# Differential heads two slabs later, merged rows transposed inside a slab, stick-breaking sums by heads, and an opening loaded in quarters

### Which function is being tuned?

```python
# first block
z = rms_norm(x, norm_g) @ w_in          # q,k,v of retention and of differential attention, 4 gates
o_r = retention(...); o_r = rms_norm(o_r) * silu(gate_r);  y_r = o_r @ ret_w_o
s = q @ k.T - slope * dist;  p = softmax(s)                # 8 heads, two maps each
o_d = (p[:, 0] - lam * p[:, 1]) @ v;  o_d = rms_norm(o_d) * silu(gate_d);  y_d = o_d @ diff_w_o
m = sigmoid(mg_r) * y_r + sigmoid(mg_d) * y_d              # the merged rows
x = x + m @ w_out
# second block: FFN, convolution, FFN, keys and values, FFN, stick-breaking attention, FFN, norm
z = q @ k.T * scale                                        # 16 heads, causal
weights = exp(log_sigmoid(z) + exclusive_reverse_cumsum(log_sigmoid(-z)))
o = weights @ v
```

### Which lines change?

Four things change. The differential heads start at s = 24 in place of 22, and the transposes of their output move from s = 36 to 38. The second pair of transposes of the merged rows stands between the two token halves of slab 44, not behind the slab, and ScalarE and VectorE take it at s = 44. In the stick-breaking attention the cumulation of a pair is done one head at a time, the first head behind the values product of an earlier pair, and the lists of ScalarE and VectorE are written out in another order. In the opening the left half of x and the first slab are loaded in pieces, alternating, and the second half of the left transposes is done inside slab 0.

```diff
-        DIF0 = 22
+        DIF0 = 24
         ORT = 34
-        ODT = 36
+        ODT = 38
...
+            def first_quarter(kt, landed_):
+                sp_.dma_start(raw[:, 0, kt * CW:(kt + 1) * CW], w_in[kt * P:(kt + 1) * P, W_IN_COLS[0]:W_IN_COLS[0] + CW])\
+                    .then_inc(landed_, 16)
+
+            x_part(slice(0, 2 * P), x_left)
+            first_quarter(0, quarter_landed[0])
+            first_quarter(1, quarter_landed[1])
+            x_part(slice(2 * P, CW), x_mid)
+            first_quarter(2, quarter_landed[2])
+            first_quarter(3, landed[0])
+            square(1, w_in, [(W_IN_COLS[c], half) for c, half in start[1:2]])
+            x_part(slice(CW, D), x_right)
             square(2, w_in, [(W_IN_COLS[c], half) for c, half in start[2:]])
...
-            def slab(k, g, half, Th, Tl, tokens=natural, split=None):
+            def slab(k, g, half, Th, Tl, tokens=natural, split=None, between=None):
...
                 for t in range(TT):
+                    if t == 1 and between:
+                        between()
...
+            def first_turn(kts):
+
+                for kt in kts:
+                    for t in range(TT):
+                        last = nc.tensor.transpose(first_tp[kt][:, t * P:(t + 1) * P], h[:, t, kt * P:(kt + 1) * P],
+                                                   ident[:, :])
+                    last.then_inc(tp_ready if kt % 2 else turned, 1)
+
             pe.wait_ge(x_left, 32)
-            for kt in range(SLAB_K):
-                for t in range(TT):
-                    last = nc.tensor.transpose(first_tp[kt][:, t * P:(t + 1) * P], h[:, t, kt * P:(kt + 1) * P], ident[:, :])
-                last.then_inc(tp_ready if kt % 2 else turned, 1)
-            stay_busy(8)
+            first_turn(range(0, 2))
+            stay_busy(4)
...
+            def merged(half_):
+
+                pe.wait_ge(acc_free, 2 * (WD + half_) + 2)
+                for q in range(2):
+                    kt = 4 * half_ + 2 * q
+                    fill(12 + 2 * half_ + q, of(h), (kt, kt + 1))
+
+            def merged_right():
+                merged(1)
...
+                            if kt == 1 and t == 0:
+                                pe.wait_ge(x_mid, 32)
+                                first_turn(range(2, 4))
...
-                slab(s, c, half, Th, Tl, split=split)
+                slab(s, c, half, Th, Tl, split=split, between=merged_right if s == 2 * WO else None)
...
-                if s in (2 * WO - 2, 2 * WO):
-                    half_ = (s - 2 * WO + 2) // 2
-                    pe.wait_ge(acc_free, 2 * (WD + half_) + 2)
-                    for q in range(2):
-                        kt = 4 * half_ + 2 * q
-                        fill(12 + 2 * half_ + q, of(h), (kt, kt + 1))
+                if s == 2 * WO - 2:
+                    merged(0)
...
-            def stick_cumulate(i):
-
-                pe.wait_ge(s_spm, 2 * i + 2)
-                for e in range(2):
-                    bank, m = spair[i % SP][:, e, :], sp[:, i % SP, e, :]
-                    mm_(bank[:, 0:T], ntri[:, :], m[:, 0:T], start=False, stop=False, skip_group_check=True)
-                    mm_(bank[:, P:T], nones[:, :], m[:, T:3 * P], start=False, stop=False, skip_group_check=True)
-                    last = mm_(bank[:, T:3 * P], ntri[:, :], m[:, T:3 * P], start=False, stop=True,
-                               skip_group_check=True)
-                last.then_inc(s_cum, 1)
+            def stick_cumulate(i, e):
+
+                pe.wait_ge(s_spm, 2 * i + e + 1)
+                bank, m = spair[i % SP][:, e, :], sp[:, i % SP, e, :]
+                mm_(bank[:, 0:T], ntri[:, :], m[:, 0:T], start=False, stop=False, skip_group_check=True)
+                mm_(bank[:, P:T], nones[:, :], m[:, T:3 * P], start=False, stop=False, skip_group_check=True)
+                mm_(bank[:, T:3 * P], ntri[:, :], m[:, T:3 * P], start=False, stop=True,
+                    skip_group_check=True).then_inc(s_cum, 1)

             def stick_pv(i):
                 pe.wait_ge(s_exp, i + 1)
+                if i == 0:
+                    pe.wait_ge(acc_free, 2 * pq.g + 4)
...
-            turned_slab(pq.k + 3, pq.g + 1, 1)
+            turned_slab(pq.k + 3, pq.g + 1, 1, range(0, 2))
             pe.wait_ge(pad_ready, 3)
-            stick_cumulate(0)
+            stick_cumulate(0, 0)
+            stick_cumulate(0, 1)
+            turned_slab(pq.k + 3, pq.g + 1, 1, range(2, 4))
+            stick_cumulate(1, 0)
             for i in range(SP, SH // 2 + 3):
                 if i < SH // 2:
                     stick_score(i)
                 if i < SH // 2 + 2:
-                    stick_cumulate(i - 2)
+                    stick_cumulate(i - 2, 1)
                 if i == SH // 2 + 2:
                     out_part(po.k, o_first, 0, 1)
                 stick_pv(i - 3)
...
+                if i < SH // 2 + 1:
+                    stick_cumulate(i - 1, 0)
...
             cast_part(0, range(0, 1))
             first_hi(1)
             cast_part(0, range(1, 2))
+            cast_part(0, range(2, 3))
             first_hi(2)
             first_hi(3)
-            cast_part(0, range(2, 3))
             cast_part(0, range(3, 4))
...
-                if s in (2 * WO - 1, 2 * WO + 1):
-                    n = (s - 2 * WO + 1) // 2
+                if s in (2 * WO - 1, 2 * WO):
+                    n = s - 2 * WO + 1
...
+            for i in range(SP):
+                stick_log1p(i)
+            for n in range(SH // 2):
+                act.wait_ge(s_arg, n + 1)
+                A_(wexp[:, n % SP, :, :], wexp[:, n % SP, :, :], ACT.Exp).then_inc(s_exp, 1)
+                if n >= 1:
+                    stick_out_hi(n - 1)
+                if n + SP < SH // 2:
...
+            stick_clamp(0)
+            stick_clamp(1)
+            stick_softplus(0)
+            stick_clamp(2)
+            stick_softplus(1)
+            for n in range(SH // 2):
+                stick_log_weights(n)
+                if n + 2 < SH // 2:
+                    stick_softplus(n + 2)
...
+                if n + SP < SH // 2:
+                    stick_clamp(n + SP)
+                if n >= 1:
+                    stick_out_lo(n - 1)
...
```

More of the change, by code:

```diff
@@ L288, in build @@
         small_landed = sem("small_vectors_landed")
-        x_left = sem("x_left_landed"); x_right = sem("x_right_landed")
+        x_left = sem("x_left_landed"); x_mid = sem("x_mid_landed"); x_right = sem("x_right_landed")
         tops_landed = [sem(f"slab{i}_top_landed") for i in range(3)]
+        quarter_landed = [sem(f"first_quarter{i}_landed") for i in range(3)]
         part_hi = [sem(f"slab{i}_part_high") for i in range(3)]; part_lo = [sem(f"slab{i}_part_low") for i in range(3)]
@@ L372, in _, with x_part @@
         def _(sp_):
-            def x_half(n, landed_):
-                cols = slice(n * CW, (n + 1) * CW)
+            def x_part(cols, landed_):
                 for t in range(TT):
                     sp_.dma_start(h[:, t, cols], A["x"][0, t * P:(t + 1) * P, cols]).then_inc(landed_, 16)
-            x_half(0, x_left)
             def load(k, top, bottom, halves=2):
@@ L414, in _ @@
             start = pair_order(18)
-            square(0, w_in, [(W_IN_COLS[c], half) for c, half in start[:2]])
-            x_half(1, x_right)
+            def first_quarter(kt, landed_):
[9 more added lines that the diff above has]
+            x_part(slice(CW, D), x_right)
             square(2, w_in, [(W_IN_COLS[c], half) for c, half in start[2:]])
@@ L1055, in stick_score @@
                     pe.wait_ge(acc_free, 2 * pq.g + 2)
-                if i == 4:
-                    pe.wait_ge(acc_free, 2 * pq.g + 4)
                 if i >= SP:
@@ L1180, in cast_part @@
                 cols = slice(kts.start * CW, kts.stop * CW)
-                if kts.start < 2:
+                if k == 0 and kts.start < 3:
+                    act.wait_ge(quarter_landed[kts.start], 16)
+                elif kts.start < 2:
                     act.wait_ge(tops_landed[k], 16)
@@ L1407, in stick_out_hi, with stick_log1p @@
                 A_(aT_hi[:, j, :], acc[0][j % 2][:, 0:T], ACT.Copy).then_inc(s_hi, 1)
[L1409 to L1422, removed]
+            def stick_log1p(i):
+                e = sp_raw[:, i % SP, :, :]
+                act.wait_ge(s_min, i + 1)
+                A_(e, e, ACT.Exp).then_inc(act_step, 1)
+                act.wait_ge(act_step, i + 1)
+                A_(e, e, ACT.Ln, bias=1.0).then_inc(s_ln, 1)
+            for i in range(SP):
[6 more added lines that the diff above has]
+                if n + SP < SH // 2:
+                    stick_log1p(n + SP)
+                if n == SH // 2 - 2:
                     cast(po.k + 1, late=2)
-                if i == SH // 2 + 1:
+                if n == SH // 2 - 1:
                     cast(po.k + 2)
+            stick_out_hi(SH // 2 - 1)
             for s in range(1, 4):
@@ L1572, in _ @@
```

(42 more changed lines are left out.)

### Where does the old version spend its time?

The page is one execution under the profiler, slowest core; times in us unless marked ns, Lnnn a source line. Parts: engine busy times, 40 slices in busy tenths (PEclk is TensorE's granted clock), DMA queues, the critical chain, the costliest instruction groups (busy, mean ns, idle before and its releaser), DMA issues.

```text
span 1278.1 us, 16726 instructions
## 1 busy us (share of the span) xinstructions
PE 1263.8 (99%) x6846; PEld 1076.8 (84%) x6846; DVE 827.2 (65%) x953; ACT 618.1 (48%) x761; POOL 87.0 (7%) x122
## 2 busy tenths in 40 slices
PE   8999999999999999999999999999999999999998
PEld 7888877888988888879888889898888888988886
DVE  6565676667667655676777655566674666776652
ACT  5354577443555534444555543355553354555542
POOL 2223110000000002001000000000000110100000
PEclk9999999999999999999999999999999999999999
DMA  8654544456665566544565554656655513666540
GB/s 304 210 161 157 184 142 134 167 196 197 191 190 185 174 216 215 184 131 151 180 197 193 201 174 157 197 165 198 198 166 196 172 60 103 212 196 198 198 165 33
DMA packets 165067, 225.27 MB, mean 176 GB/s; under 512 B 7456, under 2 KB 105860, under 8 KB 164992
## 3 DMA queue, kind: packets, MB, share of 16 engines
q1 hardware_dynamic: 163168, 220.23, 52.8%
q0 software_dynamic: 1808, 3.98, 1.0%
q10 hardware_dynamic: 16, 0.00, 0.0%
HBM read 223.14 MB, written 1.05 MB: 175 GB/s over the span
## 4 chain that ended last, share of the span: by engine, by line
PE 96%; DVE 2%; ACT 1%; DMA 1%; issue 0%; SPq 0%; DVEq 0%; ACTq 0%
PE acc L664 15%; PE acc L607 15%; PE acc L609 15%; PE acc L608 15%; PE att L664 8%; PE acc L662 8%; PE att L662 4%; PE acc L638 2%; PE acc L642 2%; PE acc L640 2%; PE tp L685 1%; DVE wlo L1488 1%; PE att L607 1%; PE att L608 1%; PE att L609 1%; DMA raw<-in_w_in_dram 1%
## 5 line engine op out<-in xcount | busy, mean ns | idle before, releaser
L1488 DVE TENSOR_TENSOR wlo<-raw,whi 128x2048 fp32r<-128x2048 f32 x205 | 467.7, 2289 | 167.4 <-ACT whi L1142 166.9
L1142 ACT ACTIVATE whi<-raw 128x2048 fp32r<-128x2048 f32 x205 | 389.1, 1914 | 103.8 <-PE acc L609 94.6
L664 PE MATMUL acc<-aT,whi 128*128 128x512 f32 x832 | 291.0, 391 | 0.0
L662 PE MATMUL acc<-aT,wlo 128*128 128x256 f32 x832 | 233.6, 281 | 0.0
L664 PEld LDWEIGHTS acc<-aT,whi 128*128 128x128 f32 x832 | 155.6, 187 | 33.9
L607 PE MATMUL acc<-whi,aT 128*128 128x512 f32 x432 | 171.8, 398 | 1.8 <-DVE wlo L1566 1.8
L609 PE MATMUL acc<-wlo,aT 128*128 128x512 f32 x432 | 168.5, 390 | 0.0
L608 PE MATMUL acc<-whi,aT 128*128 128x512 f32 x432 | 168.2, 389 | 0.0
L664 PE MATMUL att<-aT,whi 128*128 128x512 f32 x448 | 157.8, 391 | 0.0
L662 PEld LDWEIGHTS acc<-aT,wlo 128*128 128x128 f32 x832 | 157.2, 189 | 0.0
L607 PE MATMUL acc<-whi,hT_hi 128*128 128x512 f32 x348 | 137.7, 396 | 0.0
(11 more groups left out here) (327 smaller groups left out, 1633.1 us busy)
## 6 DMA issues: line engine op xcount, KB each, us to landing
raw<-in_ffn_w_gate_dram SPq DMA_DIRECT2D x88, 512.0 KB, 4.0
raw<-in_ffn_w_up_dram SPq DMA_DIRECT2D x88, 512.0 KB, 5.2
raw<-in_ffn_w_down_dram SPq DMA_DIRECT2D x88, 512.0 KB, 4.7
raw<-in_w_in_dram SPq DMA_DIRECT2D x72, 512.0 KB, 4.8
raw<-in_conv_w_pw_dram SPq DMA_DIRECT2D x24, 512.0 KB, 4.7
raw<-in_w_kv_dram SPq DMA_DIRECT2D x16, 512.0 KB, 5.0
raw<-in_ret_w_o_dram SPq DMA_DIRECT2D x8, 512.0 KB, 4.7
raw<-in_diff_w_o_dram SPq DMA_DIRECT2D x8, 512.0 KB, 4.3
```

The lines of the kernel that those rows point to most:

```text
L662: mm_(bank[:, 0:T], wlo[:, slot, cols], aT_hi[:, kt, :], start=half == 0 and j == 0, stop=False, skip_group_check=True)
L664: last = mm_(bank[:, :], whi[:, slot, cols], aT[:, kt, :, :].rearrange("p a n -> p (a n)"), start=False, stop=half == 1 and j == SLAB_K - ...
L1142: A_(whi[:, slot, :], raw[:, slot, :], ACT.Copy).then_inc(hi_ready, 1)
L1488: V.tensor_tensor(wlo[:, slot, :], raw[:, slot, :], whi[:, slot, :].bitcast(F32), ALU.subtract)\
```

### What were the times without the change?

| | before |
|---|---|
| median of 3 runs | 1279.21 us (1279.03 to 1279.25) |
| profiled execution, its own time | 1279.83 us |
| its span | 1278.1 us |
| TensorE matmul (PE) busy | 1263.8 us, 99% |
| TensorE weight loads (PEld) busy | 1076.8 us, 84% |
| VectorE (DVE) busy | 827.2 us, 65% |
| ScalarE (ACT) busy | 618.1 us, 48% |
| GpSimd (POOL) busy | 87.0 us, 7% |
| chain that ended last | PE 96%, DVE 2%, ACT 1%, DMA 1% |
| mean DMA rate | 176 GB/s, 225.27 MB |
| granted clock in all 40 slices | nine tenths or more |

### What was expected?

The prediction took TensorE, busy for 99% of the span, to bound the kernel. Its terms summed as 2.1 + 1.1 + 1.3 + 1.0 = 5.5 us off, to 1273.7 us, with 1271.8 to 1276.2 us in 8 of 10 cases.

### What happened to the run time?

Run time stayed within half a per cent, down by 0.30%.

| | before | after |
|---|---|---|
| median | 1279.23 us (8 runs, 1278.80 to 1280.17) | 1275.66 us (8 runs, 1275.12 to 1275.74) |
| ratio | | 0.9970, 95% interval 0.9961 to 0.9980 |
| profiled execution, its own time | 1279.83 us | 1275.37 us |
| its span | 1278.1 us | 1273.6 us |

The kernel is faster by 3.57 us, 0.3%. The two profiled executions differ by 4.46 us.

A forecast was written before the change was run, and what follows sets the result against it.

The forecast's parts named there:

- sum of 5.5 us: Whole kernel: attention 2.1, merged rows 1.1, heads 1.3 and opening 1.0 us off, giving 1273.7 us.
- TensorE bounds the kernel, so the change is worth the idle time that it takes: Whole kernel: TensorE is busy for 99% of the span; the gain is idle time taken from it less what is added.
- Merged rows: Slab 44: transposes in mid-slab let 2.7 us of matmuls cover the copies, removing the wait for `bT_lo`, 1.1 us off.
- Differential heads two slabs later: Differential heads: moving them frees the retention gates and cuts the 1.8 us of waits behind `attw`, 1.3 us off.
- waits at the gates of chunks 14 and 15: Differential heads, two slabs later: the gates of chunks 14 and 15 would both meet a head.
- Stick-breaking attention summed one head at a time: Stick-breaking attention: 0.9 us of matmuls behind the values product cover most of `wexp`, taking away five waits, 2.1 us off.
- Opening, x and the first slab loaded in alternating pieces: Kernel start, 1.8 us of waiting: a quarter lands about 2 us sooner, 1.0 us off, 0 to 2.
- VectorE's list as the brake: Opening: the second slab's low part at 13.90 us stands behind the statistics on VectorE and moves less.

### Why the sum of 5.5 us was too large and the time still in range

The change took 3.57 us, 1279.23 to 1275.66 us, of 5.5 us forecast; the time lay inside the range of 1271.8 to 1276.2 us and the direction was right. **The main cause of the gain** is that TensorE, busy for 99% of the span, lost three groups of waits on its own path: in the stick-breaking attention (that stretch became 1.54 us shorter), at the merged rows (1.36 us) and at the differential heads (1.24 us), 4.14 us together by the chains of waits. Each part run alone on the kernel before took off about that: 1.74, 1.38 and 1.25 us of median time, each with an interval of about 1.1 us to either side. The fourth part, the opening loaded in quarters, gave nothing. The busy time of TensorE did not shrink (1263.8 and 1264.2 us). The time, 1275.66 us, lies near the slow end of the range: two terms were 1.9 us too large together, against 0.3 us that one was too small, and the range was wide enough for it.

**"TensorE bounds the kernel, so the change is worth the idle time that it takes": right.** The 2.93 us gained by the first block's exit at 308 us were still there 700 us later, ahead of the stick-breaking attention. The weights' loads and the two other engines had room for the shift.

**Merged rows, whose transposes moved into the middle of slab 44, 1.1 us off: right, a little small.** The wait of 1.1 us for `bT_lo` went, and with it the slow first product behind the wait (0.47 for 0.23 us): 1.36 us. The row was finished 0.7 us ahead of the transposes.

**Differential heads two slabs later, 1.3 us off: right in size, off in one detail.** It was 1.24 us, and the waits for `attw` fell by 1.32 us, from 1.76 to 0.44; where the 0.08 us between them went was not found. The long wait, of the second head beside a heavy retention gate, is gone. The short one of 0.44 us the forecast laid to the gate of chunk 14, and it expected waits at the gates of chunks 14 and 15 after the shift. The sixth head now meets chunk 14 and does not wait; the eighth and last head waits 0.44 us at chunk 15, as the eighth did at chunk 14 before. So the wait stayed with the last head, which has no next head's scores ahead of its transposes. That this and not the gate makes it is not shown, since the last head shares its step with a gate in both orders.

**Stick-breaking attention summed one head at a time, 2.1 us off: the term was 1.54 us.** All five waits for `wexp` went; whether by the new order on TensorE or by the rewritten lists of ScalarE and VectorE no run tells. What the step left out is the price of taking the two heads' sums apart. TensorE works in three shapes here, 64 by 128 for the scores, 128 by 128 for the sums and 128 by 64 for the values, and the first product of the sums (two records in the trace) takes 0.63 us behind a change of shape and 0.43 us in a row of like ones, its weights being loaded 0.20 us later. The new order has four changes per pair of heads for three. The one more costs 0.20 us, and 0.07 us comes back because the scores no longer follow a wait: 0.13 us for each of some five pairs. With the two sums put side by side again the round fell from 3.80 to 3.60 us, which shows the price. That kernel was no faster as a whole (1277.78 against 1277.68 us): four such rounds gave 0.8 us, and the last rounds took 0.7 us of it back, 0.5 us of that in a wait for the mask of the last pair. The Trainium skill, "TensorEngine Tiling (Array Packing)", section "Key Properties", says that a change of the tiling mode, as against a change of tile within one, drains TensorE. The trace is in line with it, with the weights of a sum loaded 0.20 us later behind a change; it does not show the drain itself.

**Opening, x and the first slab loaded in alternating pieces, 1.0 us off: this is the step that failed.** Run alone on the kernel before it gave nothing: 1279.73 against 1279.42 us, ratio 1.0002, interval 0.9993 to 1.0010, which leaves room for 0.9 us at most. It failed twice.

First, the wait of 1.8 us that the step rested on was a draw. In four other executions with the same opening the wait was 0.3, 0.3, 0.6 and 0.8 us, and the first product stood at 8.46 to 9.48 us in place of 9.96 us. The first cast behind the slab's DMA moved over 1.5 us (6.96 to 8.46 us). The one profile of before was the latest of five, which fits its execution's 0.6 us above the median. The other four lay -0.06, -0.89, -0.23 and +0.18 us from theirs, with first products +0.11, -0.81, -0.21 and +0.21 us from the mean, so in these five the draw makes up most of how far an execution lay from its median. The Trainium skill, "DMA: Bandwidth & Descriptors", section "Latency and other measured facts", puts the latency of HBM at 0.2 us on the mean and 2 us under high load. The spread of 1.5 us at the kernel's start is compatible with that, but no run here tells the latency of HBM from the order in which the transfers were served.

Second, what the quarters gain at the front is lost before the transposes in slab 1. The first product is 1.2 us sooner on the mean (two executions against five), and the way from it to the transposes of slab 1 takes 10.05 us in place of 8.42. In it are 0.43 us of transposes (the step had said 0.9 us, which is what all eight take, and four moved) that TensorE used to do while it had nothing else, a wait of 0.2 us for the second pair of x's low parts, and one of 0.4 us for slab 1's low part, each with a slow restart. The forecast had named VectorE's list as the brake, with the statistics of x ahead of slab 1, but gave it too little weight. With the statistics moved behind that low part, the opening alone came to 1278.90 us, 0.83 us less, and the wait at slab 1 was gone; against the kernel before even that is no gain clear of noise (ratio 0.9995, interval 0.9986 to 1.0004). Set against the mean of five, in which slab 1's transposes start at 17.69 us and not at 18.37 us, the forecast's 1.0 us would have been 0.3 us before any of this.

With the opening at nothing and the attention at 1.54 us the sum is 1.54 + 1.36 + 1.24 = 4.1 us, and with the 0.3 us by which the opening alone lay above its kernel before, which is within the noise, 3.8 us. Measured were 3.57 us, with an interval of 2.6 to 5.0 us.

### What carries over to other kernels?

Where one engine fills 99% of the span, count its waits, and take the change to be worth those that it removes; but a wait for the first transfers of a program is one draw from a spread, and needs several executions before it is priced. When matmuls are moved under a wait, count the changes of array shape that the new order makes, and when an engine gets its data sooner, look at once at what its neighbours do in front of the next thing that it needs: here 1.2 us of statistics ahead of a low part.

### What did the runs show of the hardware?

- A change from 64 by 128 or 128 by 64 to 128 by 128 matmuls costs TensorE 0.20 us: a float32 product of 256 columns, which the trace shows as two records, takes 0.63 us behind it and 0.43 us behind a like one, in the steady rounds of the three orders run. The change to the other two shapes has no row without it to compare with.
- A product behind a wait starts slowly, 0.47 us from it to the next for 0.23 us in a stream, so taking away a wait of 1.1 us gave 1.36 us.
- The first half slab from HBM was ready for its cast at about 6.96, 7.56, 7.88, 7.98 and 8.46 us in five executions with the same order of transfers; from the first product on, those five ran alike to 0.04 us as far as slab 1's transposes.
